# Merge bias added by VectorE instead of TensorE, transposes at the head of a burst, x split ahead of the row blocks

**Profiler page.** One profiled execution on the slowest core, in us unless ns is written; L12 is line 12 of the kernel. 1 busy time (PEld: TensorE's weight loads), 2 busy tenths in 40 slices (PEclk: granted clock), 3 DMA queues, 4 the chain that ended last, 5 costly groups with the idle time before them and its releaser, 6 DMA issues.

```text
span 485.5 us, 5119 instructions; the slowest of 8 cores (476.3 to 485.5 us)
## 1 busy us (share of the span) xinstructions
PE 443.1 (91%) x1796; PEld 237.4 (49%) x1796; DVE 235.2 (48%) x365; ACT 188.5 (39%) x256; POOL 27.5 (6%) x60
## 2 busy tenths in 40 slices
PE   6789999999999999999999999999999996794750
PEld 2546373565565654646556464737374732231210
DVE  2643254443564643544646553638162758622225
ACT  3530247016263535361736263436154356110000
POOL 0010101010000000000010000010000000010002
PEclk9999999999999999999999999999999998797995
DMA  7999999669889869798998989898889999999932
GB/s 187 330 343 314 334 337 341 211 212 310 250 294 265 309 216 279 239 318 254 305 311 254 312 280 288 286 319 268 242 257 303 340 340 331 309 334 270 340 123 47
DMA packets 39923, 135.99 MB, mean 280 GB/s; under 512 B 4739, under 2 KB 7539, under 8 KB 39570
## 3 DMA queue, kind: packets, MB, share of 16 engines
q1 hardware_dynamic: 36610, 130.56, 84.0%
q10 hardware_dynamic: 2944, 3.35, 2.3%
q0 software_dynamic: 336, 1.67, 1.4%
HBM read 134.95 MB, written 0.62 MB: 279 GB/s over the span
## 4 chain that ended last, share of the span: by engine, by line
PE 76%; DMA 13%; DVE 4%; SPq 2%; ACT 2%; issue 1%; POOL 0%; DVEq 0%; ACTq 0%
PE ps L579 28%; PE ps L515 12%; PE ps L516 12%; PE ps L517 12%; DMA sb_all_raw<-row_w 10%; PE ps L574 6%; DMA sb_all_raw<-ub_w 3%; PE ps L535 2%; PE ps L528 1%; PE ps L527 1%; PE ps L529 1%; SPq L470 1%; DVE sb_long_z L1053 1%; DVE sb_long_z L1052 1%; PE ps L591 1%
## 5 line engine op out<-in xcount | busy, mean ns | idle before, releaser
L515 PE MATMUL ps<-sb_long_x_s,sb_long_hi 128*128 128x512 f32 x256 | 104.5, 408 | 8.0 <-DVE sb_long_x_s L806 6.0
L579 PE MATMUL ps<-sb_all_raw,sb_long_x_own 128*64 128x512 f32 x448 | 107.6, 597 | 0.0
L517 PE MATMUL ps<-sb_long_x_s,sb_long_lo 128*128 128x512 f32 x256 | 101.2, 395 | 0.0
L516 PE MATMUL ps<-sb_long_x_s,sb_long_hi 128*128 128x512 f32 x256 | 101.2, 395 | 0.0
L806 DVE TENSOR_TENSOR sb_long_lo<-sb_all_raw,sb_long_hi 128x1024 fp32r<-128x1024 f32 x32 | 39.1, 1223 | 76.6 <-ACT sb_long_hi L657 76.5
L515 PEld LDWEIGHTS ps<-sb_long_x_s,sb_long_hi 128*128 128x128 f32 x256 | 48.1, 188 | 32.6 <-issue 9.5
L579 PEld LDWEIGHTS ps<-sb_all_raw,sb_long_x_own 128*64 128x64 f32 x448 | 32.2, 136 | 64.6 <-issue 64.2
L719 ACT ACTIVATE sb_long_low<-ps 64x512 f32<-64x512 f32 x30 | 17.8, 594 | 114.9 <-PE ps L579 114.8
L958 DVE TENSOR_TENSOR sb_long_val<-ps,sb_long_low 64x512 f32<-64x512 f32 x26 | 17.7, 682 | 81.3 <-ACT sb_long_low L719 81.3
L657 ACT ACTIVATE sb_long_hi<-sb_all_raw 128x1024 fp32r<-128x1024 f32 x32 | 33.9, 1060 | 56.5 <-DMA sb_all_raw<-ub_w 56.1
L517 PEld LDWEIGHTS ps<-sb_long_x_s,sb_long_lo 128*128 128x128 f32 x256 | 48.1, 188 | 11.6
(11 more groups left out here) (107 smaller groups left out, 431.5 us busy)
## 6 DMA issues: line engine op xcount, KB each, us to landing
sb_all_raw<-row_w SPq DMA_DIRECT2D x184, 512.0 KB, 9.0
sb_all_raw<-ub_w SPq DMA_DIRECT2D x32, 512.0 KB, 10.3
sb_long_tail_raw<-row_w SPq DMA_DIRECT2D x24, 512.0 KB, 18.6
sb_all_raw<-long_x_hist SPq DMA_DIRECT2D x8, 432.0 KB, 10.8
sb_long_small_raw<-lru_w ACTq DMA_DIRECT2D x16, 128.0 KB, 6.8
sb_long_pool_w<-pool_w ACTq DMA_DIRECT2D x1, 1024.0 KB, 11.2
sb_long_x_own<-long_x_own SPq DMA_DIRECT2D x4, 160.0 KB, 9.5
sb_long_z<-long_x_rows POOLq DMA_DIRECT2D x1, 512.0 KB, 9.3
```

The costliest lines, as they stand in the source:

```text
L515: pe.matmul(out, hi, b.x_s[:, k, 0:r.u], start=k == 0, stop=False)
L516: pe.matmul(out, hi, b.x_s[:, k, r.u:], start=False, stop=False)
L517: ins = pe.matmul(out, lo, b.x_s[:, k, 0:r.u], start=False, stop=k == DT - 1)
L579: ins = pe.matmul(out, x, w, start=begin, stop=end)
```

**Timings so far.**

| what | value |
|---|---|
| median of 3 runs (lowest to highest) | 489.86 us (489.67 to 491.24) |
| the profiled execution: its time / span of its slowest core (core 2, long) | 487.43 us / 485.5 us |
| spans of the long cores | 479.6 to 485.5 us |
| TensorE / VectorE / ScalarE busy, core 2 | 91% / 48% / 39% |
| last chain, core 2 | PE 76%, DMA 13%, DVE 4% |
| bias matmuls L535, core 2 | x16 (two records each), 8.5 us, mean 613 ns |
| end of a burst to the start of the next, core 2, without a turn (213.76 to 226.56 us) | 12.80 us |
| the same with one turn of 0.39 us inside (257.68 to 271.06 us) | 13.38 us |
| DMA, 190 to 213 / 236 to 257 / 327 to 353 us | 270 / 310 / 256 GB/s, share 0.86 / 0.99 / 0.85 |
| DMA, 388 to 417 us | 334 GB/s, share 1.00 |
| short core: bias pieces of the chain / split of x behind the first row split | mostly 1.05 us / 2.42 us |

**Task.**

```python
proj = einsum('btd,de->bte', x, w_in)
u_a, gate_a, u_b, gate_b, m_a, m_b = split(proj, cuts)
# pooling branch on u_a -> y_a = mixed_a * silu(gate_a); recurrence on u_b -> y_b = h * silu(gate_b)
g_a = sigmoid(m_a + b_merge[0])
g_b = sigmoid(m_b + b_merge[1])
merged = g_a * (y_a @ w_proj_a) + g_b * (y_b @ w_proj_b)
y = layernorm(ALPHA * x + merged @ w_out, ln_g, ln_b)
```

**Modification.** The bias is no longer a matmul. Each panel's 512 values are broadcast by a DMA of SyncE's queue to all 128 partitions (256 KB in SBUF), into one of two places, behind the weights of the panel's block 6; the third and later ones first wait until VectorE has used the place. VectorE adds the bias as it takes the sum from PSUM: on long cores with two adds (upper half plus bias, then lower half plus that), where before ScalarE copied the upper half and VectorE added once; on the short core one add in place of a copy. On long cores turns are taken only at the head of a burst, at least 8 steps after their unit. The short core splits all of x before any row block, where before it did so in four parts between them.

```diff
-USE, LAG, LAST_LAG = 3, 10, 4
+USE, LAG, EDGE_LAG, LAST_LAG = 3, 10, 8, 4
...
                 if tick >= 0 and t % every == every - 1:
+                    if self.at_edges:
+                        self.turn_due()
                     for _ in range((tick + 1) * blocks // ticks - done):
                         self.row()
...
-            while self.due and self.due[0][0] <= 0:
...
+            if not self.at_edges:
+                self.turn_due()
...
             sp.dma_start(raw, io["row_w"][row_offset(*which)]).then_inc(landed[plan.raw[j]], 16)
+            kind, p, h = which
+            if kind in ("m_a", "m_b") and h == BIAS_WITH:
+                m = p + (PANELS if kind == "m_b" else 0)
+                if m >= 2:
+                    sp.wait_ge(s.row_val, plan.merge_units[m - 2] + 1)
+                sp.dma_start(b.bias[:, m % 2, :], io["b_merge"][m].partition_broadcast(P)).then_inc(s.bias_landed, 16)
...
-    def merge_bias(u, kind, p):
-        if kind in ("m_a", "m_b"):
-            pe.wait_ge(s.bias_landed, 32)
-            pe.matmul(ps[0:tok, BANK_ROW[u % 2], :], b.pick[:, p + (PANELS if kind == "m_b" else 0), :], b.bias[:, :], start=False, stop=False)
...
-            if first and a == 0:
-                merge_bias(u, kind, p)
...
-        if not r.halves or plan.units[u][0] == "u_a":
+        if not r.halves or plan.units[u][0] in ("u_a", "m_a", "m_b"):
             return
...
-    own_steps = [plan.at["u_b", 0, part] for part in range(OWN_PARTS)]
+    for part in range(0 if r.older else OWN_PARTS):
+        x_own(part)
...
+        if kind in ("m_a", "m_b"):
+            m = plan.merge_units.index(u)
+            dve.wait_ge(s.bias_landed, 16 * (m + 1))
+            dve.wait_ge(s.block_used, plan.done[j])
+            if r.halves:
+                dve.wait_ge(s.row_val, u)
+                dve.tensor_tensor(b.low[:, :], ps[OWN:P, BANK_ROW[u % 2], :], b.bias[OWN:P, m % 2, :], ALU.add).then_inc(s.row_low, 1)
+                dve.wait_ge(s.row_low, plan.lows[u])
+                dve.tensor_tensor(b.val[:, u % 2, :], src, b.low[:, :], ALU.add).then_inc(s.row_val, 1)
+            else:
+                dve.tensor_tensor(b.val[:, u % 2, :], src, b.bias[0:tok, m % 2, :], ALU.add).then_inc(s.row_val, 1)
+            return
```

More of the change, by code:

```diff
@@ L101, in __init__ @@
         self.steps, self.blocks, self.units, self.turns = [], [], [], []
-        self.mixing, self.mix_in = None, {}
+        self.mixing, self.mix_in, self.at_edges = None, {}, self.r.halves
         self.at, self.due, self.todo, self.tick_end = {}, [], [], []
@@ L123, in __init__ @@
                 self.tick_end.append(len(self.steps) - 1)
+        self.at_edges = False
         for unit in LAST:
@@ L146, in step, with turn_due @@
                 d[0] -= 1
-            while self.due and self.due[0][0] <= 0:
[L148 to L151, removed]
+            if not self.at_edges:
+                self.turn_due()
+    def turn_due(self):
+        while self.due and self.due[0][0] <= 0:
+            turn = self.due.pop(0)[1]
+            self.at["turn", *turn] = len(self.turns)
+            self.turns.append(turn)
+            self.steps.append(("turn", *turn))
     def block(self, b):
@@ L180, in row @@
                     self.step(("mix", self.mixing[1]))
-                    self.due.append([LAG, ("mix", self.mixing[1])])
+                    self.due.append([EDGE_LAG if self.at_edges else LAG, ("mix", self.mixing[1])])
                     self.mixing = None
@@ L187, in row @@
                 if turn:
-                    self.due.append([LAST_LAG if turn == "out" else LAG, (turn, p)])
+                    self.due.append([LAST_LAG if turn == "out" else EDGE_LAG if self.at_edges else LAG, (turn, p)])
     def ranks(self):
@@ L271, in follow @@
                 self.behind[i + USE].append(("use", s[1]))
+        self.merge_units = [u for u, unit in enumerate(self.units) if unit[0] in ("m_a", "m_b")]
         upto = lambda kinds: [sum(k in kinds for k, _, _ in self.units[:u + 1]) for u in range(len(self.units))]
@@ L314, in inputs_of @@
     s = {"x_own": (P, DT, r.xo), "x_rows": (r.tok, D),
-         "keep": (P, r.starts), "mean": (r.xo, GROUPS, r.tok), "pick": (8, 8, r.tok)}
+         "keep": (P, r.starts), "mean": (r.xo, GROUPS, r.tok)}
     if r.older:
@@ L364, in allocate @@
             ("pool_half", [P, PT], F32), ("ident", [r.tok, r.tok], F32), ("keep", [P, r.starts], F32),
-            ("pick", [8, 8, r.tok], F32), ("bias", [8, PANEL], F32),
+            ("bias", [P, 2, PANEL], F32),
             ("conv_rows", [P, DT, r.conv_rows], F32), ("h_rows", [P, DT, r.h_rows], F32),
@@ L442 @@
 WARM_SLOT = UB_RAW + 11
+BIAS_WITH = 6
 def sync_program(sp, nc, r, b, plan, s, io, landed):
@@ L639, in scalar_program @@
     act.dma_start(b.params[:, :], io["params"]).then_inc(s.params_landed, 16)
-    act.dma_start(b.pick[:, :, :], io[r.name + "_pick"]).then_inc(s.bias_landed, 16)
-    act.dma_start(b.bias[:, :], io["b_merge"]).then_inc(s.bias_landed, 16)
     act.dma_start(b.keep[:, :], io[r.name + "_keep"]).then_inc(s.keep_landed, 16)
@@ L755, in scalar_program @@
                 split(j)
-        if not r.older and i in own_steps:
-            x_own(own_steps.index(i))
         if i == plan.at["u_b", 0, 4]:
@@ L1227 @@
         "params": np.concatenate([channels(a[n]).transpose(0, 2, 1).reshape(P, -1) for n in ("conv_w", "conv_b", "lru_ba", "lru_bx", "lru_L", "pool_scale")], axis=1),
-        "b_merge": a["b_merge"].reshape(8, PANEL), "ln_g": a["ln_g"].reshape(1, D), "ln_b": a["ln_b"].reshape(1, D),
+        "b_merge": a["b_merge"].reshape(8, 1, PANEL), "ln_g": a["ln_g"].reshape(1, D), "ln_b": a["ln_b"].reshape(1, D),
         "ident": np.eye(P, dtype=f)}
@@ L1248 @@
         keep[begins // OWN] = 0
-        pick = np.zeros((8, 8, r.tok), f)
-        for p in range(8):
-            pick[p, p] = 1
         mean, mean_hist = np.zeros((r.xo, GROUPS, r.tok), f), np.zeros((r.samples * HIST, GROUPS, r.tok), f)
@@ L1262 @@
             mean[r.look + np.arange(r.tok), g, np.arange(r.tok)] -= 1
-        mine = {"x_own": x[:, :, r.older:], "x_rows": stream[r.hist:], "pick": pick, "mean": mean, "keep": np.broadcast_to(keep, (P, r.starts))}
+        mine = {"x_own": x[:, :, r.older:], "x_rows": stream[r.hist:], "mean": mean, "keep": np.broadcast_to(keep, (P, r.starts))}
         if r.older:
```

**Forecast.** The prediction took TensorE, almost never idle up to 394 us on the slowest long core, to bound the main stage, with the tail following. Sum: 489.9 - 13.8 (biases) - 1.0 (turns) + 1.0 (losses), given as 476.0 us, range 472.5 to 481.

**After the run.** Faster: a run takes 2.7% less time than it did.

| | median us (lowest to highest) |
|---|---|
| before | 490.11 (489.67 to 491.24) |
| after | 476.73 (475.10 to 477.22) |

The ratio is 0.973, 95% interval 0.9705 to 0.9754: 13.4 us less. The profiled execution after took 477.07 us, with a span of 475.2 us on its slowest core, a long one (core 1).

The account below looks back on a forecast made before the run.

Parts of the forecast that it names:

- TensorE sets the time of the main stage: Slowest long core up to 394 us: TensorE almost never idle, so the tail starts earlier by what the main stage saves.
- A bias costs 1.6 to 2.0 us: Row-matmul bursts, long cores: one bias adds 2.0 us, two add 3.1, by breaking the halves' pairing; 13.8 us in all.
- A turn moved to the head of a burst saves 0.2 us: Transposes inside u_b stretches, long cores: moving each to a burst's head wins about 0.2 us, about 1 us for five.
- Losses to the broadcasts and to VectorE: Eight broadcasts add 2 MB, some 6 us of transfers, mostly with slack; VectorE's eight adds are off the path; 1 us allowed.
- The tail shifts with the main stage: Tail after the last u_b: waits for weights, 28.65 us in one piece, and starts earlier by the main stage's saving.
- The short core stays below the long ones: Short core, ending at 476.3 us before: would end at about 467 us, below the long cores' 471.
- The strongest way to slower: Weights' queue: broadcasts waiting for an earlier panel's sum starve the row ring over 2 us per panel; about 493 us; slower 0.02.

**Why the prediction was nearly right.**

The change was forecast to take 490 us to 476.0 us; it took 476.7. The main cause of the gain is the bias matmuls taken off TensorE on the seven long cores, which end last. With that part alone the kernel took 478.3 us, and the main stage, from the second burst of row matmuls to the last u_b matmul, was 13.4 us shorter (340.5 to 327.1 us) on each long core whose TensorE had no new wait.

1. *TensorE sets the time of the main stage, so what it sheds reaches the end.* Right. With nothing in its way the stage went from 340.5 to 325.6 us, and the whole time fell by 13.4 us.
2. *A bias costs 1.6 to 2.0 us, twice its own 1.00 us; 13.8 us in all.* Right: 13.4 us. The 0.4 us is in one burst, the first with a bias, which also holds a mix (the pooling branch's matmuls): 1.5 us were put down for it, and it became 1.15 us shorter (11.60 to 10.45 us, turn left out). The group of bias matmuls shows 8.5 us busy, so whoever takes its busy time for its price misses 4.9 of 13.4 us. A record of a row matmul takes about 0.59 us, but in the chain 40 of them take 8.73 us, 0.22 us each. The kernel's u_a blocks, whose left side has 80 columns and so cannot stand in one half, take 0.44 us a record (the row below: 24 in 10.46 us): two records of 64 columns pass in the time of one of 80. The trace before shows what happens at a panel's start:

```profile
50.27 10.46 PE ps L574 x24
...
342.08 1.00 PE ps L535 x2
343.08 7.02 PE ps L579 x32
350.10 1.00 PE ps L535 x2
351.09 2.72 PE ps L579 x10
```
This is the chain of the slowest core before; from 342.08 us on it is in a burst with two biases. The two records of a bias take 1.00 us, alone in their half of the array. Ahead of the first, two row records also stand alone and take 1.00 us for the 0.44 us of their share in a pair. The 32 between the two biases run at 0.22 us each: they pair again, by their order each block's upper half with the next block's lower half. The last 10 take 2.72 us, which fits eight at 0.22 us each and the last two about 1 us alone. So a burst pays 1.00 us per bias and about 0.56 us twice: 1.00 + 1.00 + 0.56 + 0.56 = 3.12 us for two (12.73 - 9.59 = 3.14 measured), and about 2 us for one (10.73 - 8.73 = 2.00). A run bears this out: with the bias behind both halves of its block, as one matmul in each half and so twice the bias work, a burst with one bias took 9.89 us, not 10.73, and the kernel 484.9 us where the kernel before took 489.7. So the cost is not one of count. How much of the gain is the partner's and how much that of the place was not measured. The Trainium skill, "TensorE: Matmul & The Clock Gate", Part 3 on packing small matmuls, says that matmuls of few columns run concurrently when their outputs lie in different column groups; the 0.22 us a record agrees.

3. *A turn moved to the head of a burst saves 0.2 us, 1 us in all.* The mechanism was right, the size was not: with the turns alone moved, the main stage was 1.5 us shorter (340.5 to 339.0 us). Two turns that come to the same head take 0.64 us together, where inside the u_b stretches each lengthened its stretch by 0.59 us. The first u_b matmul behind a burst or a turn takes 0.43 us in the chain where the others take 0.24 us. A turn inside a stretch pays that once more; at the head it does not. The Trainium skill, "TensorEngine Tiling (Array Packing)", Key Properties, says that changing the tiling mode drains the engine; the 0.2 us behind each change of shape would fit it, but no run separates a drain from other causes.
4. *Losses to the broadcasts and to VectorE, said to be off the path: about 1 us.* Slightly too small, and the place was only half seen. The forecast counted 2 MB against transfer time to spare. The shorter bursts use some of that time up as well: in 213 to 236 us the DMA share of one long core (core 1) was 0.89 before, 0.93 with the change but each broadcast cut to a single partition, so that the other rows get no bias, and 1.00 with the whole change. Then a u_b block lands late, VectorE takes the split of it in its own order ahead of the sum of a gate_b panel, and TensorE waits. So at this one place VectorE was on the path. That gave back 0.8 us on three long cores and 2.8 us on one. With the broadcasts cut to a single partition no core had this wait, and the kernel took 474.7 us.
5. *The tail shifts with the main stage.* Right as far as the runs show. From the last u_b matmul to the end the long cores took 98.4 us in the mean with the whole change, and 97.6 to 98.3 us in four other kernels (the turns alone, the bias part alone, the bias in both halves, the broadcasts cut to one partition). The 95.8 us of the profiled execution before stand alone: its long cores spanned 482.1 us in the mean, where six other executions of the same kernel had 484.5 to 485.5 us.
6. *The short core stays below the long ones.* It did in the profiled execution, with 465.4 us of span, from 476.3. Its split of x now runs from 14.5 us on, while its first weights are still under way; before, it ran at 36.6 us, and TensorE's wait ahead of its first gate matmul, 10.9 us, ended on it. In one of the four executions after, though, it took 475.2 us, as much as the slowest long core, with a granted clock of 0.946 where the other three show 0.959 to 0.962. So it has come close to setting the time.
7. *The strongest way to slower, the queue stalling behind a wait for an earlier sum.* It did not come about. The queue's own waits on core 1, the slowest after:

```profile
SPq L484 <- PE ps L588: 142.9, 105, 7.9
SPq L482 <- PE ps L533: 114.4, 15, 11.0
...
SPq L490 <- DVE sb_long_val L968: 3.2, 1, 3.2
```
The columns are us in total, times, and the longest. L490 is the broadcast: it waited once, 3.2 us, against 257 us that the queue waits for places of weights in the two rows above. Nor is this wait what delays the u_b block of step 4. Its longest was 0.6 us on the core that lost 2.8 us and 4.1 us on one that lost nothing, and on both it fell between 180 and 200 us, more than 40 us ahead of the loss.

The forecast missed by 0.7 us. Its own terms add up to 476.1 us and not 476.0. The bias brought 13.4 us for 13.8 and the turns 1.5 us for 1.0, and that these two errors cancelled was luck. Of the main stage's 14.9 us, 13.4 reached the end by the medians, so the loss was 1.5 us and not 1.0. The interval of the ratio allows a gain of 12.1 to 14.5 us, so this last 0.5 us is within the spread. What the runs do show as wrong is the account of that loss: VectorE off the path, and transfers with time to spare.

**What to carry to other kernels.**

Where matmuls of half width run two at a time, price an instruction by the difference between two otherwise equal bursts in the chain, not by its busy time: one odd matmul costs itself and leaves its neighbours without partners. If it has to stay on TensorE, give it a partner in the other half (here 1.16 us in place of 2.00, though the place changed too). When TensorE gets faster, look at the DMA share of the same stretch first, since what moved off TensorE as a broadcast load falls due just where the transfers have lost their slack.

**What was not expected of the hardware.**

Two bias matmuls of 8 rows, with their four records, in different halves of the array took 1.00 us together, as long as one of them alone; two row matmuls of 128 rows in the two halves take 0.87 us, four records as well. What the extra 0.13 us comes from (the 8 rows, or both matmuls reading the same operand) stays open; no run tells.

And two bias matmuls in one burst cost less than twice one (3.14 us for both, 2.00 us for one alone in its burst), since the row matmuls between them find new partners.
